# One common order and one list of loads for an eight-core hybrid attention layer

**Profiler page.** How to read it: one execution, slowest core, us unless ns; L and a number is a source line. 1 busy time by engine, 2 the same in 40 slices (tenths; PEclk the granted TensorE clock), 3 DMA queues, 4 the chain that set the end, 5 groups by cost and what they waited for, 6 DMA issues and landing times.

```text
span 253.3 us, 5071 instructions; the slowest of 8 cores (249.3 to 253.3 us)
## 1 busy us (share of the span) xinstructions
PE 234.7 (93%) x1796; PEld 208.0 (82%) x1796; DVE 196.2 (77%) x395; ACT 157.1 (62%) x488; POOL 131.6 (52%) x162
## 2 busy tenths in 40 slices
PE   8749999799999999999999999999798799999995
PEld 3539999798788898989999999998575677668985
DVE  0596787922676897998999999999999999898232
ACT  4459595563746528766969699465995448657020
POOL 2133384715008315987642379663089976898400
PEclk9999999999999999999999999999889979999999
DMA  6999409427000296047064550399920001800002
GB/s 156 302 330 328 142 1 211 132 91 166 1 0 3 84 257 160 0 128 206 2 168 166 152 183 5 78 214 214 363 103 5 0 0 38 213 4 1 3 0 83
DMA packets 16555, 29.70 MB, mean 117 GB/s; under 512 B 1169, under 2 KB 13329, under 8 KB 15506
## 3 DMA queue, kind: packets, MB, share of 16 engines
q1 hardware_dynamic: 16528, 29.38, 41.8%
q10 hardware_dynamic: 2, 0.00, 0.0%
HBM read 28.86 MB, written 0.52 MB: 116 GB/s over the span
## 4 chain that ended last, share of the span: by engine, by line
PE 39%; DVE 33%; DMA 14%; ACT 7%; issue 5%; SPq 1%; POOL 0%; DVEq 0%; ACTq 0%; POOLq 0%
PE ps L1281 10%; DVE selmask L1053 10%; DMA w_raw<-in_w_chunks 10%; PE ps L1277 9%; DMA x_in<-in_x 4%; DVE w_low L1011 4%; PE ps L1399 3%; PE ps L1449 3%; PE ps L1461 3%; PE ps L1321 3%; PE ps L1240 2%; ACT attention L973 2%; PE ps L1434 2%; PE ps L1406 2%; DVE topk_state L1074 2%
## 5 line engine op out<-in xcount | busy, mean ns | idle before, releaser
L703 POOL TENSOR_TENSOR w_low<-w_raw,w_high 128x512 fp32r<-128x512 f32 x36 | 51.8, 1440 | 34.6 <-ACT w_high L782 32.1
L1281 PE MATMUL ps<-w_high,ht_parts 128*128 128x256 f32 (+1 forms) x384 | 51.5, 288 | 0.0
L1281 PEld LDWEIGHTS ps<-w_high,ht_parts 128*128 128x128 f32 x384 | 48.1, 196 | 0.3
L1053 DVE TENSOR_SCALAR_CACHE_REDUCE selmask<-score,topk_state 128x1024 bf16<-128x1024 f32 x33 | 44.0, 1334 | 1.0
L769 ACT ACTIVATE junk<-ps 128x64 bf16<-128x64 f32 (+2 forms) x74 | 16.8, 246 | 18.7 <-PE ps L1281 18.7
L1281 PE MATMUL ps<-w_low,ht_parts 128*128 128x256 f32 (+1 forms) x192 | 26.4, 280 | 0.0
L670 POOL TENSOR_SCALAR ssq<-ssq 128x1 f32<-128x1 f32 (+2 forms) x24 | 6.9, 289 | 36.1 <-ACT va L803 18.5
L1281 PEld LDWEIGHTS ps<-w_low,ht_parts 128*128 128x128 f32 x192 | 24.3, 192 | 0.0
L782 ACT ACTIVATE w_high<-w_raw 128x2048 fp32r<-128x2048 f32 x10 | 19.4, 1938 | 4.4 <-DMA w_raw<-in_w_chunks 4.4
L671 POOL TENSOR_TENSOR ssq<-ssq,minus_half 128x1 f32<-128x1 f32 (+2 forms) x24 | 20.7, 861 | 2.5
L1281 PE MATMUL ps<-w_high,hq_parts 128*128 128x256 f32 (+1 forms) x160 | 21.9, 289 | 0.0
(11 more groups left out here) (193 smaller groups left out, 545.2 us busy)
## 6 DMA issues: line engine op xcount, KB each, us to landing
w_raw<-in_w_chunks SPq DMA_DIRECT2D x16, 1024.0 KB, 7.9
x_in<-in_x SPq DMA_DIRECT2D x8, 512.0 KB, 12.8
attention<-in_lines SPq DMA_DIRECT2D x8, 256.0 KB, 7.2
w<-in_w_cmp SPq DMA_DIRECT2D x1, 1024.0 KB, 6.1
wo_raw<-in_w_chunks SPq DMA_DIRECT2D x1, 1024.0 KB, 7.7
w_raw<-in_w_narrow SPq DMA_DIRECT2D x1, 896.0 KB, 9.9
attention<-in_lines SPq DMA_DIRECT2D x4, 192.0 KB, 7.1
x_in<-in_xq SPq DMA_DIRECT2D x1, 512.0 KB, 10.4
```

Of the source, the lines that this page charges most:

```text
L703: nc.gpsimd.tensor_tensor(lo.bitcast(F32R), raw, hi, ALU.subtract).then_inc(s_wlo_pool, 1)
L1053: link(nc.vector.tensor_scalar(selmask[:, :], score, at, start, op, ALU.add, accum_out=into))
L1281: last = mm(bank[:, 0:w.shape[1]], h.bitcast(F32R), w, start=begin, stop=end)
```

**Old kernel.**

| | us |
|---|---|
| median of 3 runs | 254.8 (254.34 to 256.54) |
| the profiled execution | 255.09 |
| its span, slowest core (others 249.3 and up) | 253.3 |
| TensorE busy (matmul) | 234.7 (93%) |
| VectorE busy | 196.2 (77%) |
| ScalarE busy | 157.1 (62%) |
| GpSimd busy | 131.6 (52%) |

**Reference program.**

```python
h = rms_norm(x, norm_g)
proj = h @ w_in                       # 1024 x 3552, split into the parts below
(q_a, c_kv, q_idx, k_idx, w_idx, z_a, q_b, k_cmp, v_cmp, k_slc, v_slc, k_win, v_win, g_b, z_b) = split(proj)
# A: score = sum_h w_idx * relu(q_idx . k_idx), top 256 keys for each query,
#    softmax(q_a . k_a + bias) over them, k_a and v_a from rms_norm(c_kv) @ w_kv_up_a
# B: compressed, selected-block and 512-wide window attention, each softmax with a
#    relative-position bias, mixed by sigmoid gates
x = x + concat(o_A * silu(z_A), o_B * silu(z_B)) @ w_out
```

**Patch.** Both lists of words are replaced. The loads become a third list, `LOADS`, that the sync engine walks through. The steps that take roots for the normalised units (`rt`) get places of their own in the list for GpSimd, where they used to follow the unit's own word. A word `warm` is known, but not used in the list. Who does which step also changes: ScalarE now copies SM, QI0, KC, QB1, QA0, Z1, KW, Z3 and O0; VectorE copies QI1, KS, QA1 and Z0; GpSimd copies QB0, Z2 and O1 to O3. VectorE takes both low pieces of QA0 from GpSimd. Words that carry the change, cut from the lists:

```diff
 ORDER = """
-scale.0 root.0 scale.1 high.dve.SM low.dve.SM.0 sq.0 spread root.1 sq.1 root.2 x.0 sq.2 scale.2 x.1 low.dve.SM.1 sq.3
-scale.3 x.2 root.3 high.act.QI0 sq.4 sq.5 scale.4 gains root.4 root.5 sm.0 x.3 sm.1 scale.5 x.4 norm.sm.0
...
-low.pool.QB0.0 score.7 search out.kc.3 bit.30 low.pool.QB0.1 low.pool.QB0.2 low.pool.QB0.3 bit.29 bit.28 kc.3 bit.27
-bit.26 ks.0 up.0 high.dve.QA0 high.act.QB1 bit.25 low.pool.QB1.0 norm.ks.0 low.pool.QB1.1 qb.0 low.pool.QB1.2 ks.1
...
+scale.0 spread root.0 root.1 scale.1 sq.0 sq.1 x.0 scale.2 sq.2 xv.1 high.act.SM root.2 sq.3 low.dve.SM.0 sq.4
+low.dve.SM.1 scale.3 gains root.3 root.4 scale.4 sq.5 x.2 rt.sm.0 rt.sm.1 sm.0 sm.1 x.3 scale.5 high.act.QI0 norm.sm.0
...
+out.kc.1 low.pool.KC.3 low.dve.KS.1 score.6 score.7 low.pool.QB0.0 kc.3 qb.0 low.pool.QB0.1 out.kc.2 search
+low.pool.QB0.2 low.pool.QB0.3 out.kc.3 rt.up.0 ks.0 bit.30 up.0 bit.29 norm.ks.0 high.act.QB1 low.pool.QB1.0
+low.pool.QB1.1 bit.28 ks.1 low.pool.QB1.2 low.pool.QB1.3 bit.27 rt.up.1 high.act.QA0 bit.26 cmp rt.up.2 norm.up.0 up.1
+bit.25 tr.ks.0 bit.24 bit.23 up.2 low.dve.QA0.0 bit.22 low.dve.QA0.1 norm.ks.1 bit.21 norm.up.1 bit.20 add tr.up.0
...
+LOADS = """
+x.0 eye x.1 x.2 c.SM x.3 small x.4 x.5 c.QI0 x.8 x.6 c.QI1 x.7 c.KC causal cmp_small c.QB0 c.KS cmp_weights c.QB1
+c.QA0 c.QA1 c.Z0 c.Z1 c.KW c.Z2 c.Z3 strip.c strip.w strip.a strip.b c.O0 c.O1 c.O2 c.O3 x_res
+"""
 ATTENTION = """
-qk.0 qk.1 qk.2 high.act.O0 dscale.0 qk.3 dscale.1 dscale.2 qk.4 low.pool.O0.0 qk.5 t.0 dscale.3 qk.6 t.1 low.pool.O0.1
...
+qk.0 qk.1 pscale.0 qk.2 pscale.1 high.act.O0 qk.3 pscale.2 qk.4 qk.5 low.pool.O0.0 tv.0 dscale.3 qk.6 t.1 qk.7
...
```

The hand-written loads before, and their walk through the list after:

```diff
-                load_x(0)
-                sp.dma_start(eye, c_line).then_inc(s_eye, 16)
-                load_x(1)
-                load_chunk(CH_SM)
-                sp.dma_start(o_small[:, :], small).then_inc(s_small, 16)
-                for n in range(2, 4):
-                    load_x(n)
...
-                load_strip("b", strip_b, NH, 0)
-                load_strip("w", strip_w, NH, AT_W + SPAN)
-                load_strip("a", strip_a, 0, 0)
-                for n in range(N_OUT - 1):
-                    load_chunk(CH_O0 + n)
-                sp.wait_ge(s_sel, 1)
-                sp.dma_start(x_res, xq).then_inc(s_xr, 16)
-                load_chunk(CH_O0 + N_OUT - 1)
+                for what, n in loads:
+                    if what == "x":
+                        load_x(n)
+                    elif what == "chunk":
+                        load_chunk(n)
...
+                    elif what == "strip":
+                        if loads.index((what, n)) == [w for w, _ in loads].index("strip"):
+                            sp.wait_ge(s_pr, unit_no["kw", HALF - 1] + 1)
...
+                    elif what == "x_res":
+                        sp.wait_ge(s_sel, 1)
+                        sp.dma_start(x_res, xq).then_inc(s_xr, 16)
```

GpSimd's roots, and a wait that keeps its copies of queries off a buffer still in use:

```diff
-                if unit[0] == "ks":
-                    return
...
-                elif what == "unit":
-                    if units[n] in norm_no:
-                        root_unit(units[n])
+                elif what == "root":
+                    root_unit(n)
...
+                    if m == 0:
+                        pool.wait_ge(s_acc, NH)
+                        pool.wait_ge(s_tp, turn_of["compress", 0] + 2)
```

More of the change, by code:

```diff
@@ L144, in lay_out_small @@
             "lines": np.ascontiguousarray(lines)}
-EVENTS = {"sq": "square_x", "root": "root_x", "scale": "scale_x", "x": "x", "norm": "norm", "tr": "tr", "out": "out",
+EVENTS = {"sq": "square_x", "root": "root_x", "scale": "scale_x", "x": "x", "norm": "norm", "rt": "root", "warm": "warm", "tr": "tr", "out": "out",
           "rest": "rest", "high": "high", "low": "low", "score": "score", "bit": "bit", "gate": "gate", "search": "search",
@@ L168 @@
 ORDER = """
-scale.0 root.0 scale.1 high.dve.SM low.dve.SM.0 sq.0 spread root.1 sq.1 root.2 x.0 sq.2 scale.2 x.1 low.dve.SM.1 sq.3
-scale.3 x.2 root.3 high.act.QI0 sq.4 sq.5 scale.4 gains root.4 root.5 sm.0 x.3 sm.1 scale.5 x.4 norm.sm.0
-low.dve.QI0.0 root.6 sm.2 sq.6 tr.sm.0 norm.sm.1 scale.6 low.dve.QI0.1 high.act.QI1 x.5 sm.3 low.dve.QI1.0 sq.7
-norm.sm.2 qi.0 root.7 xv.6 norm.sm.3 scale.7 sq.8 tr.sm.1 low.dve.QI1.1 root.8 high.dve.KC tr.qi.0 scale.8 sm.4 sm.5
-x.7 norm.sm.4 qi.1 norm.sm.5 tr.sm.3 tr.sm.2 x.8 low.pool.KC.0 low.pool.KC.1 sm.6 sigmoid norm.sm.6 sm.7 tr.sm.5
@@ L174 @@
-tr.sm.6 norm.sm.7 low.pool.KC.2 low.pool.KC.3 tr.qi.1 tr.sm.4 kc.0 tr.sm.7 rest.kc.0 score.0 score.1 score.2 score.3
-high.dve.KS kc.1 out.kc.0 low.dve.KS.0 score.4 high.act.QB0 pos score.5 kc.2 low.dve.KS.1 out.kc.1 score.6 out.kc.2
-low.pool.QB0.0 score.7 search out.kc.3 bit.30 low.pool.QB0.1 low.pool.QB0.2 low.pool.QB0.3 bit.29 bit.28 kc.3 bit.27
-bit.26 ks.0 up.0 high.dve.QA0 high.act.QB1 bit.25 low.pool.QB1.0 norm.ks.0 low.pool.QB1.1 qb.0 low.pool.QB1.2 ks.1
-norm.up.0 low.pool.QB1.3 cmp up.1 low.pool.QA0.0 bit.24 low.pool.QA0.1 add bit.23 bit.22 norm.ks.1 bit.21
@@ new lines @@
+low.dve.SM.1 scale.3 gains root.3 root.4 scale.4 sq.5 x.2 rt.sm.0 rt.sm.1 sm.0 sm.1 x.3 scale.5 high.act.QI0 norm.sm.0
+low.dve.QI0.0 norm.sm.1 low.dve.QI0.1 sq.6 xv.4 sm.2 root.5 high.dve.QI1 scale.6 root.6 x.5 rt.sm.2 qi.0 low.dve.QI1.0
+sq.7 tr.sm.0 tr.sm.1 rt.sm.3 sm.3 x.6 low.dve.QI1.1 sq.8 root.7 norm.sm.2 sm.4 norm.sm.3 scale.7 sigmoid tr.sm.2
+rt.sm.4 sm.5 root.8 scale.8 norm.sm.4 x.7 rt.sm.5 qi.1 xv.8 high.act.KC norm.sm.5 tr.sm.4 sm.6 norm.sm.6 sm.7
+low.pool.KC.0 pos tr.qi.1 rt.sm.6 tr.sm.5 norm.sm.7 tr.sm.3 kc.0 low.pool.KC.1 tr.sm.6 tr.qi.0 tr.sm.7 rest.kc.0
@@ new lines @@
+score.0 score.1 score.2 high.dve.KS rt.sm.7 low.pool.KC.2 score.3 kc.1 low.dve.KS.0 score.4 score.5 out.kc.0 kc.2
+out.kc.1 low.pool.KC.3 low.dve.KS.1 score.6 score.7 low.pool.QB0.0 kc.3 qb.0 low.pool.QB0.1 out.kc.2 search
+low.pool.QB0.2 low.pool.QB0.3 out.kc.3 rt.up.0 ks.0 bit.30 up.0 bit.29 norm.ks.0 high.act.QB1 low.pool.QB1.0
+low.pool.QB1.1 bit.28 ks.1 low.pool.QB1.2 low.pool.QB1.3 bit.27 rt.up.1 high.act.QA0 bit.26 cmp rt.up.2 norm.up.0 up.1
+bit.25 tr.ks.0 bit.24 bit.23 up.2 low.dve.QA0.0 bit.22 low.dve.QA0.1 norm.ks.1 bit.21 norm.up.1 bit.20 add tr.up.0
@@ new lines @@
+bit.19 ks.2 gate.0 cmpout norm.ks.2 rows.qb.0 rt.up.3 bit.18 norm.up.2 high.dve.QA1 qb.1 qa.0 rt.up.4 up.3 ks.3
+low.dve.QA1.0 low.dve.QA1.1 tr.qb.0 tr.up.1 tr.ks.1 norm.ks.3 high.dve.Z0 norm.up.3 up.4 ks.4 qa.1 low.dve.Z0.0 bit.17
+tr.up.2 low.dve.Z0.1 tr.ks.2 rt.up.5 tr.kc.0 bit.16 bit.15 tr.up.3 low.dve.Z1.0 norm.ks.4 norm.up.4 ks.5 up.5
+low.dve.Z1.1 high.act.Z1 norm.ks.5 bit.14 norm.up.5 tr.ks.3 z.0 ks.6 bit.13 tr.ks.5 up.6 tr.ks.4 tr.up.4 low.dve.KW.0
+rows.qb.1 z.1 norm.ks.6 high.act.KW norm.up.6 ks.7 rt.up.6 low.dve.KW.1 tr.qb.1 rows.qa.0 tr.up.5 tr.up.6 up.7 bit.12
@@ new lines @@
+rt.up.7 low.pool.Z2.0 rows.qa.1 kw.0 rt.kw.0 tr.ks.6 norm.ks.7 bit.11 bit.10 kw.1 norm.up.7 bit.9 norm.kw.0 bit.8
+rt.kw.1 low.pool.Z2.1 kw.2 bit.7 rt.kw.2 bit.6 tr.up.7 low.pool.Z2.2 bit.5 rt.kw.3 tr.ks.7 high.act.Z3 norm.kw.1
+low.pool.Z2.3 kw.3 tr.kw.0 norm.kw.2 tr.qa.1 rt.kw.4 bit.4 rt.kw.5 low.pool.Z3.0 kw.4 kw.5 norm.kw.3 bit.3 norm.kw.4
+bit.2 rt.kw.6 bit.1 kw.6 kw.7 rt.kw.7 tr.kw.2 norm.kw.5 tr.kw.1 bit.0 low.pool.Z3.1 norm.kw.6 tr.kw.3 norm.kw.7
+tr.qa.0 z.2 low.pool.Z3.2 tr.kw.7 z.3 tr.z.0 select.0 low.pool.Z3.3 tr.kw.6 tr.kw.4 tr.kw.5 tr.z.1
@@ L189 @@
+"""
+LOADS = """
+x.0 eye x.1 x.2 c.SM x.3 small x.4 x.5 c.QI0 x.8 x.6 c.QI1 x.7 c.KC causal cmp_small c.QB0 c.KS cmp_weights c.QB1
+c.QA0 c.QA1 c.Z0 c.Z1 c.KW c.Z2 c.Z3 strip.c strip.w strip.a strip.b c.O0 c.O1 c.O2 c.O3 x_res
 """
 ATTENTION = """
-qk.0 qk.1 qk.2 high.act.O0 dscale.0 qk.3 dscale.1 dscale.2 qk.4 low.pool.O0.0 qk.5 t.0 dscale.3 qk.6 t.1 low.pool.O0.1
-pscale.4 qk.7 pscale.5 low.pool.O0.2 pv.0 select.1 t.2 t.3 pv.1 qk.8 low.pool.O0.3 pscale.7 qk.9 tv.4 pv.2 pv.3
-low.pool.O1.0 t.5 t.6 pv.4 dscale.8 low.pool.O1.1 dscale.6 qk.10 select.2 t.7 select.3 t.8 low.pool.O1.2 low.pool.O1.3
@@ L195 @@
[L195 to L199, removed]
@@ L200 @@
-low.pool.O3.3 qk.29 pv.21 dscale.27 t.25 t.26 pv.22 dscale.26 y.1 pv.23 pv.24 pscale.28 pv.25 t.27 t.28 qk.30 qk.31
-pscale.30 tv.29 ylow.1 pv.26 pscale.31 pv.27 pv.28 pscale.29 outb.0 outb.1 t.30 pv.29 t.31 t.32 pv.30 y.0 pv.31 pv.32
-ylow.0
-"""
+qk.0 qk.1 pscale.0 qk.2 pscale.1 high.act.O0 qk.3 pscale.2 qk.4 qk.5 low.pool.O0.0 tv.0 dscale.3 qk.6 t.1 qk.7
+low.pool.O0.1 low.pool.O0.2 pscale.4 t.2 pscale.5 pv.0 low.pool.O0.3 low.pool.O1.0 select.1 t.3 qk.8 dscale.6 pv.1 t.4
+t.5 select.2 pscale.7 low.pool.O1.1 pv.2 pv.3 qk.9 low.pool.O1.2 t.6 dscale.8 pv.4 t.7 qk.10 pv.5 t.8 t.9
@@ new lines @@
+low.pool.O1.3 t.10 select.3 dscale.9 select.4 qk.11 pv.6 pv.7 qk.12 pv.8 qk.13 t.11 pscale.10 select.5 pv.9 t.12
+dscale.11 qk.14 dscale.13 qk.15 pv.10 dscale.12 pv.11 qk.16 qk.17 pv.12 low.pool.O2.0 pscale.14 tv.13 pscale.15 qk.18
+t.14 qk.19 pv.13 pscale.17 pscale.16 qk.20 select.6 pv.14 low.pool.O2.1 low.pool.O2.2 t.15 tv.16 qk.21 pscale.20 t.17
```

(55 more changed lines are left out.)

**Outcome.** Run time went up by 2.3%.

The kernel became slower. Its median is 261.81 us (259.87 to 262.25) against 255.67 us (254.34 to 256.9) for the kernel before, a ratio of 1.0227 with a 95% interval of 1.0145 to 1.0309. The spans of the eight cores moved from 249.3 to 253.3 us up to 256.2 to 258.1 us.

The account below looks back on a forecast made before the run. The prediction took TensorE to bound the start, VectorE the bit search, and VectorE then TensorE attention. Its terms summed as 254.8 - 2 - 0 - 1 = 251.8 us, with a range of 248.3 to 255.3 us.

Parts of the forecast that it names:

- The stage up to the search: Kernel start to about 87 us, taken as bound by TensorE after its first transposes: 2 us less.
- The gap: TensorE idling 1.45 us for a VectorE step before the transposes at 49.65 us: about 1 us less.
- The start: TensorE's transposes at 17.37 us, held by an x tile behind the narrow weights; loading it ahead saves about 1 us.
- The search stage: VectorE's bit search, about 88 to 179 us, taken as bound by VectorE: no net change.
- The work term: In the bit search, VectorE takes over both low pieces of QA0, 2 x 1.22 us: 2.4 us more.
- The idle term: In the bit search, 2.4 us of VectorE's idling goes, out of at most 6.5 us.
- The transfer asked for at 109.64 us: In the bit search, a wait for chunk QA0, landed 8.16 us later; qb.0 earlier frees its slot some 20 us sooner.
- Attention: Last stage, from 179 us: two widest first scalings go to GpSimd, later probability copies return to VectorE: 1 us less.
- The ways to the other side: Strongest case for a slower kernel: late strip b and busier GpSimd, 2 us each, giving 256 us.
- the bias strip: Strip b, needed by the very first softmax, is asked for last of the strips; VectorE stands still 2 us.
- The 2 us put on the busier GpSimd: At the head of attention, GpSimd with the wide scalings and less slack holds up the first transposes: 2 us.

**Why the prediction was wrong.**

The forecast was 251.8 us with a range of 248.3 to 255.3 us and even odds of a gain over 1%; measured were 261.81 us, slower. It was the sum of three stages: 2 us less up to VectorE's bit search, nothing in the search, 1 us less in attention.

- **The stage up to the search: right in sum, not in its parts.** The forecast took 1 us off for a start of TensorE that would no longer wait for an x tile behind the narrow weights, and 1 us for one gap of 1.45 us. The search begins at 83.3 instead of 85.5 us (medians of the cores), 2.2 us sooner. The gap gave most of it: before, five cores had one of 1.4 to 1.7 us and began the search at 85.5 to 86.2 us, while the three without it began at 83.4 to 84.1; after, no core has it. The start gave less than was booked: on core 4 the transposes at 17.37 us moved to 17.00 and the first matmuls of a unit from 18.99 to 18.62, 0.4 us. Those transposes were also not TensorE's first, as the forecast had it, but those of the third x tile (it had transposed two at 8.87 and 11.87 us). After, that tile no longer waits for its transfer, but ScalarE squares it only at 13.50 us, behind its copies of the first transposed tiles.
- **The search stage: the step that failed.** The forecast for it was put as "2.4 us of idling away and 2.4 us of work on: nothing". The stage grew by 9.4 us, from 91.7 to 101.1 us. The work term was near: on core 0 VectorE's busy time in the stage rose from 86.82 to 88.21 us, 1.4 us. The idle term had the wrong sign: it rose from 4.6 us (91.44 less 86.82) to 12.5 us (100.67 less 88.21). On core 4, where it rose from 6.7 to 13.2 us, two waits are 8.5 us of it: 4.8 us for ScalarE's share of the first tile of selected keys (`tr.ks.0`) and 3.6 us for the weight chunk QA1. The forecast counted what could be taken out of the old idle time, 6.5 us at most, and did not ask what new waits the new order would bring. VectorE's high share in the old profile says that the old order had few of them, and nothing of the new one.
- **The main cause: the new list of words for that stage.** With that part of the list put back as it was, in order and in who makes which copy, and all the rest of the change kept, the kernel took 0.9965 of the time before (0.993 to 1.000). The largest single part is one word. `add`, with which ScalarE does the gelu of the compressed keys, stands behind two normalisations that need a root from GpSimd, and GpSimd makes four low pieces before that root. On core 4 ScalarE stands 1.96 us for the root, TensorE stands still for 2.95 us (2.94 to 2.97 on all cores), its granted clock falls to 0.50, and its unit `qa.0` starts 5.9 us late, at 115.32 instead of 109.40 us. With `add` alone moved ahead of the two, the stop and the low clock went, VectorE's wait for QA1 went too, the stage fell by 4.0 us and the kernel by 3.0 us, from 1.0227 to 1.0108 of the time before.
- **A second word counts only after the first.** `tr.ks.0` stands ahead of two search rounds, and VectorE waits 4.8 to 4.9 us for it. Moved behind them alone it brought nothing (1.0283): the wait shrank to 1.2 us, but TensorE's stop grew to 3.8 us and the wait for QA1 to 5.3 to 8.0 us. On top of the other move it took 1.9 us off the stage (1.0064 of the time before in all).
- **A row read wrongly.** The transfer asked for at 109.64 us was taken for the chunk QA0, and the new order, with unit `qb.0` ahead of the search, was said to free its slot some 20 us sooner. On core 4 `qb.0` ended at 93.3 us before and at 88.7 us after, 4.6 us sooner. VectorE's high copies in the old trace, in the order of its list, are QA0 at 99.92 us and QA1 at 117.82 us, so that transfer was QA1's. QA1 needs the slot of QB1, which `qb.1` frees, and on core 4 the new order moved the end of `qb.1` from about 110 us to about 115 us. What was booked as a gain was a wait that grew, on that core from 0.67 to 3.6 us. Over all cores it follows the clock: 0.9 to 1.0 us on the three cores whose granted clock between 102 and 118 us was 0.89, and 3.0 to 4.8 us on the five where it was 0.79. The stage took 99.4 to 99.5 us on the three and 100.7 to 101.8 us on the five.
- **Attention: the number met, the mechanism not shown.** The forecast was 1 us less, for the two widest scalings moved from VectorE to GpSimd. The median of the cores fell from 71.8 to 70.6 us, but it lies between two groups: four cores took 69.0 to 69.1 us at a granted clock of 1.00, and four 72.0 to 72.1 us at 0.90 or 0.95. The slowest core is one of the latter (72.02 us, against 71.81 on the slowest core before), so none of it reached the time. With the new attention list and the old search stage it took 71.7 us. That the median fell by about the forecast amount is therefore luck, as far as these runs show.
- **The ways to the other side.** The forecast named two: the bias strip that the first softmax needs comes late, so that VectorE waits at the head of attention, and GpSimd, busier with the wide scalings, holds up the first transposes of attention. In the trace after, no core waits for the strip. It appeared with other lists: up to 1.0 us with the old search stage, 2.0 us on one core with `tr.ks.0` moved alone, and 3.6 us on one core with both words moved and four low pieces back on GpSimd. It was a real mechanism, but not this outcome's. The 2 us put on the busier GpSimd have no counterpart either: attention took at most 72.1 us on any core after, and 72.0 before.
- **What stays open.** With both words moved the search stage takes 95.2 us, 3.5 us more than before. VectorE's work is 2.2 us of that (88.5 us busy instead of 86.3, medians of the cores) and its idle time 1.3 us. Giving the low pieces of QA0 back to GpSimd took 2 us of work off VectorE and did not shorten the stage (96.3 us): on core 0 VectorE then waited 3.7 us for QA1. With two search rounds moved into that wait the stage took 96.4 us, and the same core waited 2.7 us for ScalarE's high copies instead. So something other than VectorE's work holds the rest of the stage; how the other words hand over between ScalarE, GpSimd and the slots is a guess that no run here takes apart.

The Trainium skill, "TensorE: Matmul & The Clock Gate", Part 1, says that the gated clock is the resting state and that activity releases it. This trace agrees: on core 4 the granted clock was 1.00 before the stop of 2.95 us, then 0.76 and 0.50, and with TensorE busy without a pause 0.88 and 1.00 again; where the stop is missing it stayed at 1.00. "Trainium Architecture — The Big Picture" in the Trainium skill, section "Inside one NeuronCore", says that each engine has an instruction stream of its own and meets the others only through semaphores. The trace agrees: GpSimd's root released ScalarE after 1.96 us of waiting, and ScalarE's gelu released TensorE after 2.95 us.

**What to carry to other kernels.**

When a list of steps is replaced, add up for each engine what it will newly wait for, not only the idle time that could go: walk the new list and, for every word that needs another engine, look at what stands ahead of it there. Look first at steps that several others depend on (here a gelu that frees a bank for TensorE) and that now stand behind an unrelated step waiting for a slow engine. Here a wait removed from VectorE was worth nothing while TensorE was late, so move the word that holds the chain first and measure the second on top of it. Name a transfer by the copy that uses it before reasoning from it. And read a stage on the slowest core as well as by the median of the cores: a median between two groups of cores can fall while the slowest core gains nothing.

**What was not expected of the hardware.**

- A stop of TensorE of 2.95 us cost as much again through the clock: the 16 matmuls behind it took 3.78 us instead of 2.18, and `qa.0` was 5.9 us late. On all eight cores the granted clock from 102 to 118 us was 0.79 or 0.89 after, and 1.00 before and with `add` moved.
- The cores of one run fall into two groups in attention: after the change four cores needed 69.0 to 69.1 us with a granted clock of 1.00 between 179 and 213 us, and the other four 72.0 to 72.1 us with 0.90 or 0.95. Before, the three cores at 1.00 needed 69.6, 71.6 and 71.6 us and the five at 0.90 to 0.92 needed 71.7 to 72.0. The slowest core was one with a lowered clock both times, so the faster attention of half the cores did not show in the time. Why a core falls into one group or the other is not shown here.
